# Gate projection of a diffusion block: four gate blocks as seven products of half-size blocks instead of eight, with sums formed by Pool and VectorE

## The chip, the cores and the metric

The kernel runs on one NeuronCore of one Trainium2 chip. The metric is device time in microseconds (us) from the first to the last instruction of one execution. The kernel before has a median of 869.41 us over 3 runs (869.04 to 870.44). The execution that the profile describes was another one: it took 872.89 us, of which the instructions span 871.1 us.

## What is computed

One layer of a hybrid transformer block on 512 latent tokens and 256 context tokens of width 1024, all in float32. The part that matters here is the merge of four branches by sigmoid gates, cut from the reference:

```python
aq, ak, av, fu, cq, ck, cv, gq, gfw, gbw, gi, gg, gate = jnp.split(h @ w_in, IN_SPLITS, axis=-1)
...
def merge_branches(branches, gate, w_branch, w_out):
    gates = jnp.split(jax.nn.sigmoid(gate), N_BRANCH, axis=-1)
    merged = gates[0] * (branches[0] @ w_branch[0])
    for b in range(1, N_BRANCH):
        merged = merged + gates[b] * (branches[b] @ w_branch[b])
    return merged @ w_out
```

`gate` is `h` (512 x 1024) times the last 4096 columns of `w_in`: four branches of 1024 columns. `branches[b]` has 256 columns. After it come the output projection, a second norm, and a group-limited top-2 mixture of 16 experts.

## The kernel before

Everything lies transposed for this stage: `hT` holds h with its 1024 features on 8 slices (`KD`) of 128 partitions, by 512 tokens. The gate stage has 32 steps (`gate_steps`), one for each block of 128 output features: branch order 3, 1, 0, 2, two halves of 512 features each, four blocks in a half. The weights of four steps (a half) come as one load into one of three ring slots (`ring`, 8 slices of `w_in` and 2 of `w_branch`, each 512 columns wide).

A gate step is `gate_rows` on PE (the tensor engine): 8 matmuls of 128x128 by 512 tokens into one bank of `ps` (the accumulator memory), the gate logits, and 2 more into the next bank, the branch's projection. Then ACT takes `tanh` of half the logits (`tanh`, L1350), DVE forms `(tanh + 1) * projection` (`gated`, L1702), and POOL adds it to `merged` (L2218), for the steps from 8 on. Every matmul goes through the helper `mm` (L588) and every transpose through `turn` (L591), so that PE's rows in the profile all have one of these two lines.

The order is written out by hand, one instruction stream for each engine, and the streams meet only at semaphores. PE runs what it is given strictly in order. Steps 0 to 7 lie ahead of attention. Steps 8 to 23 lie under attention: it has 16 units `u` (branch A, full attention over 6 key tiles, units 0 to 7; branch C, windowed with 4 or 5 key tiles, units 8 to 15), and each unit is, on PE,

```python
                turn_probs(u)
                gate_rows(8 + u, 0, 2)
                if u + 1 < NU:
                    scores(u + 1)
                probs_v(u)
                ...
                gate_rows(8 + u, 2, KD)
                if u >= 2 and u % 2 == 0:
                    mod_sum(u // 2 - 1)
```

and on DVE, in this order: `pt_copy(u)` (copies a part of the turned probabilities), `softmax(u + 1)` (row maxima L1764, then the scaling of the exponentials L1776, which waits for ACT's exponentials L1400), `mod_partial` (one sixteenth of the conditioning product, L1666 and L1670, 4 instructions), `gated(8 + u)`. Steps 24 to 31 come behind attention, with two broadcasts through PE (`mcast`), and two small products for the router (`zc_mm`, `zrow_ready`) between them. The output projection `w_out` follows.

POOL has nothing to do under attention but the adds into `merged`. SP issues the loads.

Of the kernel before, what the change touches and what calls it, by code (L numbers as in the profile page):

```python
# [17 lines left out]
P = 128  # L18
D = 1024
KD = D // P  # L20
# [71 lines left out]
def gate_bank(g):  # L92

    if 7 <= g <= 24:
        return 6, 1
    return (0 if g % 2 else 6), 2

# [61 lines left out]
def build(nc, A, out):  # L159
    ctx = ExitStack()  # L160
    with ctx:
# [3 lines left out]
        def sem(name):  # L165
            return ctx.enter_context(nc.semaphore(name))
# [95 lines left out]
        gtmp = region(R_HC + 1024, 2, SEQ)  # L262
        m2bc = region(R1, D)
# [54 lines left out]
        sort_ready, mod_out, mod_back = sem("sort_ready"), sem("mod_out"), sem("mod_back")  # L318
# [20 lines left out]
        gate_mm, th_ready, gm_ready, merged_add = sem("gate_mm"), sem("th_ready"), sem("gm_ready"), sem("merged_add")  # L339
        mod_ready, mcast_ready, mbc_mm, mbc_ready = sem("mod_ready"), sem("mcast_ready"), sem("mbc_mm"), sem("mbc_ready")  # L340
        wo_mm, wo_add, ssq2, xn2_done, x2T_mm, h2T_act, h2T_dve = (
            sem("wo_mm"), sem("wo_add"), sem("ssq2"), sem("xn2_done"), sem("x2T_mm"), sem("h2T_act"), sem("h2T_dve"))
        rt_mm, rt_exp, gate_ready, z_ready, zc_mm, zrow_ready, zp_mm, zp_ready, tokc_mm = sem("rt_mm"), sem("rt_exp"), sem("gate_ready"), sem("z_ready"), sem("zc_mm"), sem("zrow_ready"), sem("zp_mm"), sem("zp_ready"), sem("tokc_mm")
# [25 lines left out]
        def used_value(n):  # L369

            return n // RING + 1
# [13 lines left out]
        def extra_rounds(eng, body):  # L385

            eng.wait_ge(route_ready, 1)
# [45 lines left out]
        def _(sp):  # L433
# [95 lines left out]
            def load_expert(q, e):  # L529
                load_hidden(q, e)  # L530
                load_output(q, e)
# [6 lines left out]
            load_expert(0, 0)  # L538
# [4 lines left out]
            sp.wait_ge(ring_used[(N_OUT - 1) % RING], used_value(N_OUT - 1))  # L543
            load_expert(1, 1)
# [11 lines left out]
            sp.wait_ge(sort_ready, 1)  # L556
# [29 lines left out]
        def _(pe):  # L586
# [215 lines left out]

            def turn_y(ft, bank):
# [153 lines left out]
            for g in range(24, 32):  # L957
                if g in (26, 28):

                    pe.wait_ge(mcast_ready, (g - 26) // 2 + 1)  # L960
                    for k in range(KD):
                        last = mm(ps[:, 4 + k // 4, (k % 4) * P:(k % 4 + 1) * P], mcast[:, k, :], ident, True, True)
                    last.then_inc(mbc_mm, 1)
                if g == 30:

                    pe.wait_ge(mbc_ready, 2)
                    for k in range(KD):
                        last = mm(ps[0:1, 5, 0:NE], modc[:, 3 * KD + k, 0:1], rw[:, k, :], k == 0, k == KD - 1)
                    last.then_inc(zc_mm, 1)
                if g == 31:  # L970

                    pe.wait_ge(zrow_ready, 1)
                    mm(ps[:, 5, 32:32 + NE], const("ones")[0:1, :], zrow[0:1, :], True, True).then_inc(zc_mm, 1)
                gate(g)
# [233 lines left out]
        def _(act):  # L1208
# [193 lines left out]

            exp_scores(0)
            tanh(7)
            for u, (br, j, t) in enumerate(units):
                pt_copy(u)
                if u + 1 < NU:
                    exp_scores(u + 1)
                act.wait_ge(pv_done, u + 1)
                copy(yT[:, br, j, t * P:(t + 1) * P], ps[:, 4, 0:P]).then_inc(y_copied, 1)  # L1410
                tanh(8 + u)

            for g in range(24, 32):
                tanh(g)

                if g in (26, 28):
                    i = (g - 26) // 2
                    act.wait_ge(mbc_mm, i + 1)
                    copy((m2bc, m5bc)[i], ps[:, 4:6, :].rearrange("p a b -> p (a b)")).then_inc(mbc_ready, 1)
# [71 lines left out]
        def _(dve):  # L1491
# [205 lines left out]
            def gated(g):  # L1697
                b, half, j, n = gates[g]
                dve.wait_ge(th_ready, g + 1)
                if g >= 10:  # L1700
                    dve.wait_ge(merged_add, g - 9)
                V.scalar_tensor_tensor(merged[:, half * 4 + j, :] if g < 8 else gtmp[:, g % 2, :], th[:, g % 2, :], 1.0,  # L1702
                                       ps[:, gate_bank(g)[0] + 1, :], ALU.add, ALU.mult).then_inc(gm_ready, 1)

# [89 lines left out]
            for g in range(24, 32):  # L1794
                if g == 27:
                    dve.wait_ge(mbc_mm, 1)
                    dve.wait_ge(mbc_ready, 1)
                    V.tensor_copy(mcast, modc[:, 40:48, 0:1].broadcast_to([P, KD, P])).then_inc(mcast_ready, 1)
                if g == 29:
                    V.memset(rwA[:, :, NE:32], 0.0)  # L1800
                    V.tensor_tensor(rwA[:, :, 0:NE], rw[:, :, :], A2[:, :].unsqueeze(2).broadcast_to([P, KD, NE]), ALU.mult)
                    V.tensor_reduce(fold4, ident.rearrange("p (q c) -> p c q", q=4)[:, 0:NE, :], AX.X, ALU.add)
                if g == 31:
                    dve.wait_ge(zc_mm, 1)
                    V.tensor_copy(zrow[0:1, :], ps[0:1, 5, 0:NE]).then_inc(zrow_ready, 1)
                gated(g)
# [204 lines left out]
            def place_columns():  # L2011
# [9 lines left out]
                V.tensor_copy(eid, eidf).then_inc(sort_ready, 1)  # L2021
# [146 lines left out]
        def _(pool):  # L2168
# [45 lines left out]
            for g in range(8, 32):  # L2214
                b, half, j, n = gates[g]
                ft = half * 4 + j
                pool.wait_ge(gm_ready, g + 1)
                G.tensor_tensor(merged[:, ft, :], merged[:, ft, :], gtmp[:, g % 2, :], ALU.add).then_inc(merged_add, 1)  # L2218
# [151 lines left out]
```

## Time and profile before

| | |
|---|---|
| median of 3 runs | 869.41 us |
| the profiled execution | 872.89 us (span 871.1 us) |
| PE busy | 816.0 us, 94% of the span |
| DVE busy | 380.6 us, 44% |
| ACT busy | 193.4 us, 22% |
| POOL busy | 115.4 us, 13% |
| share of PE in the chain that ended last | 91% |
| gate steps 8 to 23, under attention | 341.3 to 548.0 us |
| gate steps 24 to 31, behind it | 548.0 to 624.8 us |

An engine's busy time is the time in which it works on any instruction. The chain that ended last is followed back from the last instruction: what stands on it sets the time. Each float32 matmul appears as two records of one instruction, and PE overlaps them, so the length printed for one matmul says less than the distance between two that follow each other.

### The profile page before, as it was taken

The page shows a single profiled execution, that of the slowest core. Times are in us where ns is not written, and L with a number is a line of the kernel's source. Part 1 is how long each engine was busy: PE and PEld are TensorE (multiplying, and loading weights), DVE is VectorE, ACT ScalarE, POOL GpSimd, SP SyncE. Part 2 cuts the span into 40 slices and gives each one's busy share as a digit, 9 for nine tenths or more (in the row PEclk, how much of TensorE's full clock was granted, in tenths as well). Part 3 has the DMA queues.
Part 4 walks back from the last instruction along what each step waited for, and adds up shares of the span by engine and source line. Part 5 has one row for each costly group of instructions (what it writes and reads, how often), then busy time and mean ns, then how long its engine had stood idle before and what let it go on. Part 6 is the DMA issues. An engine that isn't in the chain of part 4 may idle for free.

```text
span 871.1 us, 9726 instructions
## 1 busy us (share of the span) xinstructions
PE 816.0 (94%) x3765; PEld 422.8 (49%) x3765; DVE 380.6 (44%) x845; ACT 193.4 (22%) x404; POOL 115.4 (13%) x103
## 2 busy tenths in 40 slices
PE   4999999999999999999999999999999668999994
PEld 2445465654664545555555555454344334344441
DVE  3219654576254433665666666110022664322221
ACT  4121156300010113322332322010013211111220
POOL 1000000000036710101011001111100012112212
PEclk9899999999999999999999999999999869999998
DMA  8962020210043305316153262832221579999934
GB/s 310 370 208 73 24 97 1 75 48 2 1 148 118 122 0 196 111 57 218 58 183 122 60 207 60 204 139 81 103 90 73 217 276 417 330 383 392 326 87 60
DMA packets 52070, 131.71 MB, mean 151 GB/s; under 512 B 8587, under 2 KB 9308, under 8 KB 47922
## 3 DMA queue, kind: packets, MB, share of 16 engines
q1 hardware_dynamic: 47698, 120.52, 38.6%
q0 software_dynamic: 3744, 8.40, 4.3%
q10 hardware_dynamic: 576, 2.10, 0.6%
q8 instruction: 32, 0.52, 0.2%
q14 instruction: 20, 0.16, 0.1%
HBM read 124.70 MB, written 10.49 MB: 155 GB/s over the span
## 4 chain that ended last, share of the span: by engine, by line
PE 91%; DMA 3%; DVE 2%; ACT 1%; issue 1%; POOL 0%; SPq 0%; POOLq 0%; DVEq 0%; ACTq 0%
PE ps L588 85%; PE ps L591 6%; DMA arena<-xd,tok_of 1%; DMA out<-arena,half_of 1%; ACT arena L1261 1%; DMA arena<-in_x 0%; DVE arena L2046 0%; ACT arena L1229 0%; DVE arena L1530 0%; POOL out L2244 0%; DVE arena L1581 0%; POOL stat L2183 0%; ACT arena L1454 0%; DVE arena L1920 0%; DVE arena L1525 0%
## 5 line engine op out<-in xcount | busy, mean ns | idle before, releaser
L588 PE MATMUL ps<-arena 128*128 128x512 f32 (+10 forms) x3002 | 733.5, 449 | 16.4 <-DVE arena L1889 4.5
L588 PEld LDWEIGHTS ps<-arena 128*128 128x128 f32 (+5 forms) x3002 | 338.6, 163 | 364.9 <-issue 346.4
L1261 ACT ACTIVATE arena<-ps 128x512 f32<-128x512 f32 (+5 forms) x132 | 55.6, 446 | 216.4 <-PE ps L588 129.7
L591 PE MATMUL ps<-tab,arena 128*128 128x128 f32 x436 | 62.7, 288 | 12.2 <-DVE arena L1530 7.1
L1702 DVE SCALAR_TENSOR_TENSOR arena<-arena,ps 128x512 f32<-128x512 f32 x32 | 22.0, 687 | 119.0 <-ACT arena L1350 118.8
L591 PEld LDWEIGHTS ps<-tab,arena 128*128 128x128 f32 x436 | 52.7, 149 | 39.7 <-issue 31.4
L2218 POOL TENSOR_TENSOR arena<-arena 128x512 f32<-128x512 f32 x24 | 30.5, 1272 | 282.5 <-DVE arena L1702 282.5
L2183 POOL TENSOR_TENSOR stat<-stat,mhalf 128x1 f32<-128x1 f32 (+2 forms) x20 | 23.2, 1162 | 317.8 <-DVE stat L1505 257.8
L1350 ACT ACTIVATE arena<-ps 128x512 f32<-128x512 f32 x32 | 19.1, 598 | 201.6 <-PE ps L588 201.6
L1670 DVE SCALAR_TENSOR_TENSOR arena<-arena,cond 128x512 f32<-128x512 f32 x56 | 42.6, 760 | 2.3 <-PE ps L591 0.6
L1764 DVE TENSOR_REDUCE stat<-ps 128x1 f32<-128x768 f32 (+2 forms) x32 | 27.4, 856 | 24.8 <-PE ps L588 24.3
L2063 DVE TENSOR_TENSOR arena<-arena,ps 128x256 f32<-128x256 f32 x12 | 5.1, 421 | 69.0 <-ACT arena L1464 69.0
L1581 DVE RECIPROCAL arena<-arena 128x256 f32<-128x256 f32 (+1 forms) x14 | 34.1, 2438 | 0.5
L1400 ACT ACTIVATE arena<-ps,stat 128x768 f32<-128x768 f32 (+2 forms) x32 | 26.0, 812 | 30.0 <-DVE stat L1769 29.5
L1648 DVE SCALAR_TENSOR_TENSOR arena<-arena,edec,ps 128x64 f32<-128x64 f32 x92 | 18.2, 275 | 15.1 <-PE ps L588 15.1
L2053 DVE SCALAR_TENSOR_TENSOR arena<-ps,gate_of,arena 128x1024 f32<-128x1024 f32 x10 | 12.8, 1284 | 26.5 <-PE ps L588 26.5
L588 PEld LDWEIGHTS ps<-tab,arena 128*128 128x128 f32 (+1 forms) x164 | 20.6, 189 | 7.4 <-issue 6.9
L2237 POOL DMA_INDIRECT out<-arena,tok_of x10 | 16.0, 1602 | 57.0 <-DVE arena L2053 57.0
L1454 ACT ACTIVATE arena<-ps,cols 128x128 f32<-128x128 f32 x48 | 18.1, 457 | 21.5 <-PE ps L591 21.5
L2231 POOL DMA_INDIRECT arena<-xd,tok_of x12 | 13.0, 1080 | 72.9 <-issue 43.8
L1464 ACT ACTIVATE arena<-ps 128x256 f32<-128x256 f32 x12 | 4.6, 384 | 81.0 <-PE ps L588 81.0
L588 PE MATMUL ps<-tab,arena 128*128 128x1 f32 (+3 forms) x164 | 20.1, 253 | 0.4
(184 smaller groups left out, 377.6 us busy)
## 6 DMA issues: line engine op xcount, KB each, us to landing
arena<-in_moe_w SPq DMA_DIRECT2D x32, 1024.0 KB, 14.2
arena<-in_w_in SPq DMA_DIRECT2D x12, 2048.0 KB, 8.8
arena<-in_mod_w SPq DMA_DIRECT2D x16, 1024.0 KB, 5.2
arena<-in_moe_w SPq DMA_DIRECT2D x32, 512.0 KB, 14.8
arena<-in_mod_w SPq DMA_DIRECT2D x4, 2048.0 KB, 16.3
arena<-in_w_out SPq DMA_DIRECT2D x2, 2048.0 KB, 12.2
arena<-in_x SPq DMA_DIRECT2D x4, 512.0 KB, 5.5
arena<-in_w_in SPq DMA_DIRECT2D x2, 1024.0 KB, 17.7
```

Of the source, the lines that this page charges most:

```text
L588: return nc.tensor.matmul(o, l, r, start=start, stop=stop, skip_group_check=True)
L591: return nc.tensor.transpose(o, i, ident[0:n, 0:n])
L1261: return A_(o, i, ACT.Copy)
L1350: A_(th[:, g % 2, :], ps[:, gate_bank(g)[0], :], ACT.Tanh, scale=0.5).then_inc(th_ready, 1)
L1400: A_(Pr[:, a, 0:w], S[:, lo:lo + w], ACT.Exp, bias=stat[:, b3:b3 + 1], scale=SCALE, accum_out=stat[:, b3 + 1:b3 + 2]).then_inc(p_ready, 1)
L1581: link(V.reciprocal(e, e))
L1648: V.scalar_tensor_tensor(H[:, 2 * d + pair, state_slot(i + 1), :], H[:, 2 * d + pair, state_slot(i), :], edec[:, t, 2 * d + pair, j:j + 1] ...
L1670: last = V.scalar_tensor_tensor(acc, modw[:, k, :], cond[:, k, 0:1], acc, ALU.mult, ALU.add)
L1702: V.scalar_tensor_tensor(merged[:, half * 4 + j, :] if g < 8 else gtmp[:, g % 2, :], th[:, g % 2, :], 1.0, ps[:, gate_bank(g)[0] + 1, :], ...
L1764: link(V.tensor_reduce(stat[:, b3:b3 + 1], S[:, lo:lo + w], AX.X, ALU.max))
L2183: G.tensor_tensor(o, o, mhalf[:, 0:o.shape[1]], ALU.pow).then_inc(root_done, 1)
L2218: G.tensor_tensor(merged[:, ft, :], merged[:, ft, :], gtmp[:, g % 2, :], ALU.add).then_inc(merged_add, 1)
```

## The change

The steps 8 to 31 are done four at a time (six "chunks" `c`, the weights of one ring slot each). The product of 1024 features by (512 output features x 512 tokens) is cut in halves along all three of its sides, and the eight products of half-size blocks are replaced by seven (Strassen's scheme, in Winograd's form). Their operands are in part sums of blocks:

- POOL forms four sums of blocks of `hT` once (`Tsum`), and for each chunk four sums of weight blocks (`Ssum`, and two in place in the ring slot), each 128 x 1024.
- PE's work in a chunk is a list of 11 fills of one bank each (`FILLS`): seven products `P` (4 parts of 2 passes over 256 tokens; a part is 2 matmuls of 256 columns) and four branch projections `b` (2 parts of one 512-column matmul). That is 36 parts, 9 for each unit of attention.
- DVE takes each product out of its bank into running sums (`take_product`; P5 needs two instructions, the others one). The logits of four steps come out of the sums two steps at a time (`pair_th`), ACT takes the tanh of a pair in one instruction of 1024 columns in place (`tanh_pair`), and DVE and POOL finish as before (`gated_of`, `merged_add`).
- Under attention (chunks 0 to 3) the fills use banks 6 and 7 in turn, so that a fill can start only when DVE has read the fill two places before it. Behind attention (chunks 4 and 5) four banks are used.
- Two other moves: the small router product's wait (`zrow`) now has 8 parts of gate work between question and answer, and the load of expert 0 is issued after the gate stage, not ahead of its last two chunks, since `Tsum` lies where it lands. `sort_ready` is folded into `route_ready`.

In the diff, cut:

```diff
+PLAIN_GATES = 8
+CHUNKS = 6
+FILLS = [("P", 1), ("P", 2), ("P", 6), ("P", 7), ("P", 5), ("P", 3), ("b", 0), ("b", 1), ("P", 4), ("b", 2), ("b", 3)]
+PARTS = [(i, sub) for i, (kind, _) in enumerate(FILLS) for sub in range(4 if kind == "P" else 2)]
+def fill_bank(c, i):
+    f = len(FILLS) * c + i
+    return 6 + f % 2 if c < 4 else (6, 7, 0, 1)[f % 4]
...
+            def gate_parts(c, first, end):
...
+                for i, sub in PARTS[first:end]:
...
+                        held = bank_before(c, i)
...
+                        elif held[1][0] == "P":
+                            pe.wait_ge(product_read, products_read(held[0], held[1][1]))
+                        else:
+                            pe.wait_ge(gm_ready, PLAIN_GATES + 4 * held[0] + held[1][1] + 1)
+                    if kind == "P":
+                        m, k0 = sub // 2, 2 * (sub % 2)
+                        for k in range(k0, k0 + 2):
+                            last = mm(ps[:, bank, m * HW:(m + 1) * HW], left[x][:, k, m * P:(m + 1) * P], right[x][:, k, :],
+                                      k == 0, k == HK - 1)
...
             for u in range(NU):
                 turn_probs(u)
-                gate_rows(8 + u, 0, 2)
+                gate_parts(u // 4, 9 * (u % 4), 9 * (u % 4) + 2)
                 if u + 1 < NU:
                     scores(u + 1)
                 probs_v(u)
...
-                gate_rows(8 + u, 2, KD)
+                gate_parts(u // 4, 9 * (u % 4) + 2, 9 * (u % 4) + 9)
...
+            def take_product(c, p):
+                dve.wait_ge(gate_mm, fills_done(c, "P", p))
...
+                elif p == 5:
...
+                    V.tensor_tensor(second[:, :, HW:CW], tb2, x2, ALU.add)
+                    last = V.tensor_tensor(ta, ta, x, ALU.add)
...
+                last.then_inc(product_read, 1)
...
             for u in range(NU):
+                c, place = u // 4, u % 4
                 pt_copy(u)
+                if place == 3:
+                    gated_of(c, 1)
                 if u + 1 < NU:
                     softmax(u + 1)
+                if place < 3:
+                    take_product(c, (1, 6, 5)[place])
                 mod_partial(u // 2, u % 2)
-                gated(8 + u)
+                take_product(c, (2, 7, 3, 4)[place])
+                if place == 2:
+                    gated_of(c, 0)
+                if place == 3:
+                    gated_of(c, 2)
+                    gated_of(c, 3)
...
+            def sums_of(c):
...
+                if c:
+                    pool.wait_ge(gate_mm, fills_done(c - 1, "P", 5))
...
+                G.tensor_tensor(S1, A21, A22, ALU.add).then_inc(sum_ready, 1)
+                pool.wait_ge(sum_ready, sums_ready(c, "S1"))
+                G.tensor_tensor(S2, S1, A11, ALU.subtract).then_inc(sum_ready, 1)
+                G.tensor_tensor(A21, A11, A21, ALU.subtract).then_inc(sum_ready, 1)
...
+            for c in range(CHUNKS):
+                last_sum_of(c)
+                if c + 1 < CHUNKS:
+                    sums_of(c + 1)
```

The places of the new order on which most hangs are the third and the fourth unit of a chunk. Each row is one instruction, or several alike (x). In the changed kernel L632 is a matmul and L635 a transpose. This is PE from the start of unit 2 to the end of its gate work:

```order
L635 MATMUL ps<-tab,arena 128x128 [waits ps_ready]
L635 MATMUL ps<-tab,arena 128x128 x5
L632 MATMUL ps<-arena 128x256 x4
L632 MATMUL ps<-arena 128x512 [waits pt_dve,pt_act]
L632 MATMUL ps<-arena 128x512
L632 MATMUL ps<-arena 128x256 x2
L632 MATMUL ps<-arena 64x128 [waits y_copied,pt_dve,pt_act]
L632 MATMUL ps<-arena 128x256 [waits product_read,sum_ready]
L632 MATMUL ps<-arena 128x256 x7
L632 MATMUL ps<-arena 128x512 [waits product_read]
L632 MATMUL ps<-arena 128x512 [waits product_read]
```

The four 128x256 rows are the end of P5; then scores and probabilities; then P3, projection 0 (which waits until P5 is read), and the first half of projection 1 (which waits until P3 is read). Before, this stretch had one gate step, whose only waits were on the tanh and the gated product of the step before it.

This is DVE in a third unit of a chunk, from the scaling of the probabilities on (L1900), in the changed kernel:

```order
L1900 TENSOR_SCALAR arena<-arena,stat 128x512 [waits dve_step]
L1821 TENSOR_TENSOR arena<-arena,ps 128x2x256 [waits merged_add,product_read,gate_mm]
L1822 TENSOR_TENSOR gain<-gain,ps 128x512
L1756 TENSOR_SCALAR arena<-arena,cond 128x512 [waits macc_mm,mod_in0]
L1760 SCALAR_TENSOR_TENSOR arena<-arena,cond 128x512 [waits dve_step] x3
L1824 TENSOR_TENSOR arena<-gain,ps 128x2x256 [waits product_read,gate_mm]
L1798 SCALAR_TENSOR_TENSOR arena<-arena,ps 128x512 [waits gate_mm,th_ready]
```

Taking P5 (L1821, L1822) and P3 (L1824) stand on both sides of the conditioning product (L1756, L1760). Before, only L1666 and L1670, the same conditioning product, and L1702 stood there.

And POOL over one chunk, before one row and now five:

```order
L2218 TENSOR_TENSOR arena<-arena 128x512 [waits gm_ready] x24
...
L2386 TENSOR_TENSOR arena<-arena 128x4x256 [waits sum_ready,gate_mm]
L2375 TENSOR_TENSOR arena<-arena 128x1024 [waits gate_mm,ring_in1]
L2377 TENSOR_TENSOR arena<-arena 128x1024 [waits sum_ready]
L2378 TENSOR_TENSOR arena<-arena 128x4x256
L2404 TENSOR_TENSOR arena<-arena 128x512 [waits gm_ready] x4
```

L2386 is the fourth sum of the running chunk, and L2375 to L2378 the first three of the next one, whose wait is on the end of P5.

## Rows read from the trace of the kernel before

**Rows 1.** The page: engines' busy time; the chain that ended last.

```profile
PE 816.0 (94%) x3765; PEld 422.8 (49%) x3765; DVE 380.6 (44%) x845; ACT 193.4 (22%) x404; POOL 115.4 (13%) x103
...
PE 91%; DMA 3%; DVE 2%; ACT 1%; issue 1%; POOL 0%; SPq 0%; POOLq 0%; DVEq 0%; ACTq 0%
```

**Rows 2.** Timeline of ACT beside the projections: start, length, what (ends of PE's groups).

```profile
85.35 0.45 ACT L1261 ACTIVATE arena<-ps 128x128 f32<-128x128 f32 x2 [3.40 <-PE ps L588]
...
88.80 0.45 ACT L1261 ACTIVATE arena<-ps 128x128 f32<-128x128 f32 x2 [3.01 <-PE ps L588]
...
95.67 0.38 ACT L1261 ACTIVATE arena<-ps 128x256 f32<-128x256 f32 x1 [6.42 <-PE ps L588]
```

**Rows 3.** Timeline, two units of branch A: start, length, engine, line, what.

```profile
376.12 0.48 DVE L1666 TENSOR_SCALAR arena<-arena,cond 128x512 f32<-128x512 f32 x1
...
376.64 2.33 DVE L1670 SCALAR_TENSOR_TENSOR arena<-arena,cond 128x512 f32<-128x512 f32 x3
...
381.25 1.51 PE L591 MATMUL ps<-tab,arena 128*128 128x128 f32 x12
...
386.02 0.96 DVE L1764 TENSOR_REDUCE stat<-ps 128x1 f32<-128x768 f32 x1 [2.80 <-PE ps L588]
...
389.48 0.62 DVE L1776 TENSOR_SCALAR arena<-arena,stat 128x768 f32<-128x768 f32 x1
...
390.01 3.10 DVE L1670 SCALAR_TENSOR_TENSOR arena<-arena,cond 128x512 f32<-128x512 f32 x4
...
394.65 0.52 PE L591 MATMUL ps<-tab,arena 128*128 128x128 f32 x3
```

**Rows 4.** Timeline, branch C, five-tile units 8 and 9.

```profile
448.43 1.06 PE L591 MATMUL ps<-tab,arena 128*128 128x128 f32 x8
...
458.30 0.48 DVE L1666 TENSOR_SCALAR arena<-arena,cond 128x512 f32<-128x512 f32 x1
...
461.23 1.29 PE L591 MATMUL ps<-tab,arena 128*128 128x128 f32 x10
...
471.32 3.11 DVE L1670 SCALAR_TENSOR_TENSOR arena<-arena,cond 128x512 f32<-128x512 f32 x4
```

**Rows 5.** Timeline, branch C, units 10 and 11.

```profile
473.65 1.25 PE L591 MATMUL ps<-tab,arena 128*128 128x128 f32 x10
...
482.40 0.48 DVE L1666 TENSOR_SCALAR arena<-arena,cond 128x512 f32<-128x512 f32 x1
...
486.64 1.07 PE L591 MATMUL ps<-tab,arena 128*128 128x128 f32 x8
...
495.20 3.11 DVE L1670 SCALAR_TENSOR_TENSOR arena<-arena,cond 128x512 f32<-128x512 f32 x4
...
498.74 1.06 PE L591 MATMUL ps<-tab,arena 128*128 128x128 f32 x8
```

**Rows 6.** Timeline, DVE beside POOL during the rotary stage.

```profile
274.37 0.69 DVE L1702 SCALAR_TENSOR_TENSOR arena<-arena,ps 128x512 f32<-128x512 f32 x1 [1.43 <-ACT arena L1350]
...
274.97 1.75 DVE L1727 TENSOR_TENSOR arena<-arena 128x768 f32<-128x768 f32 x1
...
277.65 0.99 POOL L2208 TENSOR_TENSOR arena<-arena 128x384 f32<-128x384 f32 x1
...
277.75 0.93 DVE L1505 TENSOR_SCALAR stat<-stat 128x12 f32<-128x12 f32 x1
```

**Rows 7.** Groups by line and form: busy us, mean ns.

```profile
L1731 DVE TENSOR_TENSOR arena<-arena,gain 128x768 f32<-128x768 f32 x6 | 5.7, 957 | 0.2
...
L2218 POOL TENSOR_TENSOR arena<-arena 128x512 f32<-128x512 f32 x24 | 30.5, 1272 | 282.5 <-DVE arena L1702 282.5
...
L2204 POOL TENSOR_TENSOR arena<-arena,rope 128x384 f32<-128x384 f32 x4 | 4.0, 990 | 8.3 <-DVE arena L1731 8.3
```

**Rows 8.** Timeline, PE's wait ahead of the last gate step.

```profile
615.32 0.39 PE L588 MATMUL ps<-arena,tab 1*128 1x16 f32 x2 [1.48 <-DVE arena L1805]
```

**Rows 9.** Windows near a wait of PE: busy by engine, then granted clock.

```profile
746.00:748.00 2.00, 1.53 (x3) 0.81 (x4) 0.21 (x3) 0.00 (x0) 0.22 (x1) 0.77 1.00 389
```

More of the change, by code:

```diff
@@ L262, in build @@
         gtmp = region(R_HC + 1024, 2, SEQ)
+        HK, HW = KD // 2, CW // 2
+        Tsum = {1: region(R_G + 3584, HK, HW), 2: region(R_G + 4608, HK, HW), 4: region(R_G + 5632, HK, HW),
+                3: hT[:, 0:HK, HW:CW]}
+        Ssum = [[region((R1 + 4096 if c < CHUNKS - 1 else R1 + 2048) + a * HK * HW, HK, HW) for a in range(2)] for c in range(CHUNKS)]
+        pair_th = [region(R_HC + a * 2 * SEQ, 2, SEQ) for a in range(2)]
+        ta, tb = gain12[:, 0:8, :].rearrange("p a b -> p (a b)"), region(R_G + 10752, SEQ)
         m2bc = region(R1, D)
@@ L801, in gate @@
                 gate_rows(g, 0, KD)
+            def gate_parts(c, first, end):
+                b, _, _, n = gates[PLAIN_GATES + 4 * c]
+                w = ring[:, n % RING]
+                left = {1: w[:, 0:HK, 0:HW], 2: w[:, HK:KD, 0:HW], 3: w[:, HK:KD, 0:HW], 4: w[:, HK:KD, HW:CW],
+                        5: Ssum[c][0], 6: Ssum[c][1], 7: w[:, 0:HK, HW:CW]}
+                right = {1: hT[:, 0:HK, 0:HW], 2: hT[:, HK:KD, 0:HW], 3: hT[:, HK:KD, HW:CW], 4: Tsum[4],
+                         5: Tsum[1], 6: Tsum[2], 7: Tsum[3]}
+                for i, sub in PARTS[first:end]:
+                    kind, x = FILLS[i]
+                    bank = fill_bank(c, i)
+                    if sub == 0:
+                        if (kind, x) == ("P", 1):
+                            pe.wait_ge(ring_in[n % RING], ring_value(n))
+                        if kind == "P" and x in (3, 5, 6, 7):
+                            pe.wait_ge(sum_ready, sums_ready(c, {3: "S4", 5: "S1", 6: "S2", 7: "S3"}[x]))
+                        if c == 0 and kind == "P" and x in (4, 7):
+                            pe.wait_ge(sum_ready, sums_ready(0, {4: "T4", 7: "T3"}[x]))
+                        held = bank_before(c, i)
+                        if held is None:
+                            pe.wait_ge(th_ready, PLAIN_GATES)
+                            pe.wait_ge(gm_ready, PLAIN_GATES)
+                        elif held[1][0] == "P":
[7 more added lines that the diff above has]
+                                      k == 0, k == HK - 1)
+                    else:
+                        last = mm(ps[:, bank, :], w[:, KD + sub, x * P:(x + 1) * P], yT[:, b, sub, :], sub == 0, sub == 1)
+                    if sub == (3 if kind == "P" else 1):
+                        last.then_inc(gate_mm, 1)
+                if end == len(PARTS):
+                    pe.wait_ge(gate_mm, fills_done(c, "b", 3))
+                    nc.tensor.sem_inc(ring_used[n % RING], 1)
@@ L1401, in exp_scores, with tanh_pair @@
                        accum_out=stat[:, b3 + 1:b3 + 2]).then_inc(p_ready, 1)
+            def tanh_pair(c, pair):
+                act.wait_ge(product_read, products_read(c, (3, 4)[pair]))
+                x = pair_th[pair].rearrange("p j n -> p (j n)")
+                A_(x, x, ACT.Tanh, scale=0.5).then_inc(th_ready, 1)
             exp_scores(0)
@@ new lines, in _ @@
+            G.tensor_tensor(Tsum[2], B22, Tsum[1], ALU.subtract).then_inc(sum_ready, 1)
+            sums_of(0)
+            pool.wait_ge(sum_ready, sums_ready(0, "T2"))
+            G.tensor_tensor(Tsum[4], Tsum[2], B21, ALU.subtract).then_inc(sum_ready, 1)
+            pool.wait_ge(gate_mm, PLAIN_GATES)
+            G.tensor_tensor(Tsum[3], B22, B12, ALU.subtract).then_inc(sum_ready, 1)
+            for c in range(CHUNKS):
+                last_sum_of(c)
+                if c + 1 < CHUNKS:
+                    sums_of(c + 1)
+                for j in range(4):
+                    ft = gates[PLAIN_GATES + 4 * c][1] * 4 + j
+                    pool.wait_ge(gm_ready, PLAIN_GATES + 4 * c + j + 1)
+                    G.tensor_tensor(merged[:, ft, :], merged[:, ft, :], pair_th[j // 2][:, j % 2, :], ALU.add).then_inc(merged_add, 1)
```

165 lines of the change are left out of this document (116 added, 49 removed).

## The prediction

> **What bounds the kernel now.** I read the page first, for the engine that is never idle. PE is busy for 94% of the span and makes 91% of the chain that ended last [rows 1]: less work for PE is less time, as long as nobody else takes its place. Then the timeline of one unit of attention, for the spare time of the others. Time t below runs from the first transpose of a unit on PE. In the unit that begins at 381.25, DVE can start the softmax of the next unit at t = 4.8 (386.02), since the scores come only then. It ends it at 8.8 (390.01), ends the conditioning product (`mod_partial`) at 11.9, and PE begins the next unit at 13.4 (394.65) [rows 3]. So DVE's idle time lies in the wrong places: between the probability copies and t = 4.8, and after 11.9. Work that is put behind the softmax comes late in the unit, and if PE needs its result in the same unit, PE waits.
>
> **The gain on PE.** One matmul is two records. From the ends of three groups [rows 2]: 8 matmuls of 256 columns take 88.80 - 85.35 = 3.45 us, 0.216 us a record; 8 of 512 columns take 95.67 - 88.80 = 6.87 us, 0.429 a record. Halving the columns halves the time, and the weight loads stay hidden. Four gate steps before are 80 records of 512 columns, 34.35 us. A chunk now is 7 products x 8 matmuls x 2 = 112 records of 256 columns, 24.2 us, and 16 of 512, 6.9 us, together 31.0. That is 3.3 us less for each of six chunks, **20.0 us**. PE's wait of 1.48 us ahead of the last gate step [rows 8] goes too, since 8 parts (6.9 us) now stand between the router product and its use. Gain: **21.5 us**, 13.3 of it under attention.
>
> **What DVE adds.** A take is one 512-column instruction with a source in PSUM. The gated product (L1702), of the same size with the same two sources, took 0.69 us, also beside POOL [rows 6]. Eight such instructions a chunk are 5.5 us, 33 us in all. Behind attention, where DVE does little, they are hidden: each product takes PE 3.45 us, and four banks rotate, so nothing waits. I cost chunks 4 and 5 at nothing; the cover is that three products of PE time lie between a fill and the next use of its bank. ACT's tanh is as much work as before, in fewer instructions.
>
> Under attention two banks rotate. A part is 0.86 us, and the second run of parts in a unit starts where the last 16 records (6.87 us) started before.
>
> Third unit, branch A. That start is t = 13.4 - 6.87 = 6.5. P3 (4 parts) and projection 0 (2 parts) would end at 11.7, when projection 1 needs the bank of P3. DVE: softmax until 8.8, P5 1.4, the even unit's conditioning product 2.85 (376.12 to 378.97) [rows 3], P3 0.7, so 13.75. PE waits **2.05 us** by this alone, most of it since P3 is taken behind the conditioning product.
>
> Fourth unit, branch A. The last projection needs P4's bank at 6.5 + 5 parts = 10.8. DVE: 8.8 + 3.1 (the odd unit's product [rows 3]) + 0.7 = 12.6. PE waits **1.8 us**.
>
> Branch C, third unit: its length is 12.99 (473.65 to 486.64), less some 0.8 for `mod_sum` at its end, so the second run starts at 5.3 and the bank is needed at 10.5; softmax ends at 8.75 (482.40) [rows 5], DVE is done at 13.7: **3.2 us**. Fourth unit (486.64 to 498.74): needed at 9.5, there at 8.56 + 3.1 + 0.7 = 12.4: **2.9 us**, but not in unit 15, which has no next softmax. First unit: softmax over 5 tiles ends at 9.9 (458.30), P1 read at 10.6, needed at 10.3: 0.3. Second unit: softmax ends at 10.1 (471.32), P6 read at 10.8, needed at 9.85: 1.0 [rows 4].
>
> Sum: 3.85 for each of chunks 0 and 1, 7.4 for chunk 2, 4.5 for chunk 3, **19.6 us**. This eats the gain by itself.
>
> **What POOL adds, and where it collides.** POOL's add of 384 columns takes 0.99 us and of 512 columns 1.27 [rows 7], so 2.2 ns a column: a sum of 1024 columns is an estimated 2.4 us. Do DVE and POOL disturb each other? DVE's L1727, two SBUF sources, took 1.75 us beside POOL's adds [rows 6], where L1731 of the same form takes 0.96 [rows 7]. An instruction on 12 elements (L1505) lasted 0.93 us from 277.75: it ended at 278.68, just as POOL's add did (277.65 + 0.99 = 278.64) [rows 6]. So such DVE instructions stand still until POOL's running instruction ends. The one with a PSUM source was not held.
>
> The next chunk's three sums wait for P5, done at t = 3.0 of the third unit. They run from 3.2 to about 11, right across the softmax. Its two scalings (L1776, 0.62 us, SBUF to SBUF [rows 3]) are wanted at 7.1 and 8.2. The second sum holds the first until 8.1; the third sum then slips in and holds the other until about 11.2. The softmax ends at 11.8 in place of 8.8, and everything behind it, P3's take too, is **3.0 us** later, in each of four chunks: 12.0. In the first unit of branch C the fourth sum (behind P2, t = 10.5) meets the conditioning product's start and holds it 2.4 us. DVE is then done at 10.6 + 2.4 + 2.85 + 0.7 = 16.5, which is 4.3 into the next unit; the copies end at 4.9, and the scores wanted at 3.0 wait **1.9 us**, twice: 3.8. I take 35.4 us of waits so far.
>
> No row shows a one-element instruction (the negated maximum) beside POOL. If it's held as the 12-element one was, each third unit loses about 1.0 more, 4 us in all; if not, nothing. I take the middle, 2.0. The Trainium skill (Advanced Engine Details and Errata, VectorE Performance Modes) says that the second VectorE port to SBUF is shared with GpSimd and that two-port instructions and GpSimd's block each other; it asks of a two-port instruction a largest dimension that is even, or odd and above one, so one element would not be held. The trace agrees on the hold (0.93 us for 12 elements); by the page the time would be 2 us below my sum.
>
> The first sums (`Tsum`, chunk 0) have from the end of the rotary stage to 341 us; POOL has nothing else, so nothing. Expert 0's load moves behind the gates, some 75 us before its use; nothing.
>
> **Sum.** -21.5 + 35.4 + 2.0 = +15.9, so 888.8 for the profiled execution of 872.9, and, taken off the median of 869.4 in the same way, **885.3 us**.
>
> **The rivals.**
>
> *No hold that matters.* If POOL's sums slip between DVE's instructions, or give way, waits are 19.6 against a gain of 21.5: -1.9, 867.5 us. This is the case on the other side. Its place is the third unit; it decides when the slip there is under some 0.5 us a chunk instead of 3.0. For it: POOL stood idle for 282 us ahead of its 24 adds [rows 7]. Against it: rows 6. Chance 0.17, of which 0.05 is within 0.2%.
>
> *The whole gain.* If DVE's takes come in time, -21.5, 848 us. Rows 3 and 5 speak against it: the take of P3 is behind the softmax and the conditioning product, whatever POOL does. Chance 0.08.
>
> *PE's clock falls as well.* In the third units PE would wait for more than 3 us in a row. Near 746 us it stood for some 2 us, and the granted clock of the next stretch was 0.77 in the mean of 2 us [rows 9], 1.2 GHz in part of it. If the clock stays at 1.2 GHz after each such wait for as long as the wait was, some 3.3 us, half of that is lost, 1.7 us, 4 times: 892 us. Chance 0.15.
>
> *The products don't halve.* If a record of 256 columns cost 0.25 with ever new weights, PE would lose 672 x 0.034 = 23 us of the gain where it doesn't wait. Rows 2 show ever new weights at 0.216. Chance 0.05.
>
> **How the numbers follow.** The forecast has 0.55. Low end: no hold, less 1.5 for the waits' own error, 866. High end: the clock case with all small instructions held, 896. A measurement can tell about 0.2% (1.7 us). Faster: 0.08 + 0.12 = 0.20; same 0.05; slower 0.55 + 0.15 + 0.05 = 0.75.
>
> **What would show it.** PE's waits ahead of matmuls under attention, before almost none, should sum to 30 to 40 us, released by DVE's takes (P3, P4, P5), longest in the third unit of a chunk, none behind attention. L1776's counterpart should last 1.2 us and more in third units, its usual 0.62 elsewhere. Chunks 4 and 5 should take 62 us of PE time. If the scalings keep their length beside POOL's sums, the second half of the sum is wrong; if PE does not wait for P3's take, the first is.

## The result, and the profile after

The changed kernel takes 887.47 us (median of 4 executions, 886.53 to 892.69) where the kernel before, run beside it, takes 869.92 (4 executions, 869.04 to 872.01): **1.021 times as long, 95% interval 1.017 to 1.026**. Its profiled execution took 886.68 us with a span of 884.9. The forecast was 885.3, slower.

The page of the changed kernel (engines' busy time, the chain that ended last, and the line of the matmuls), which answers to [rows 1]:

```profile
PE 800.9 (91%) x4053; PEld 477.1 (54%) x4053; DVE 428.2 (48%) x893; ACT 192.2 (22%) x392; POOL 183.5 (21%) x131
...
PE 79%; DVE 10%; DMA 4%; issue 3%; ACT 2%; SPq 0%; POOL 0%; POOLq 0%; DVEq 0%; ACTq 0%
...
L632 PE MATMUL ps<-arena 128*128 128x512 f32 (+10 forms) x3290 | 717.1, 418 | 46.8 <-DVE gain L1822 12.4
```

PE works 15 us less than before, and yet the kernel is 14 us longer: PE's share of the chain went from 91% to 79%, and VectorE has 10% of it. Idle time ahead of matmuls was 16.4 us before, by the same line of the page of the kernel before, and is 46.8 now:

```profile
L588 PE MATMUL ps<-arena 128*128 128x512 f32 (+10 forms) x3002 | 733.5, 449 | 16.4 <-DVE arena L1889 4.5
```

Where the waits are, from the list of waits of the changed kernel, PE's alone, 337 to 645 us (line waited for, us in total, times, longest):

```profile
PE ps L632 <- DVE gain L1822: 12.4, 4, 3.6
PE ps L632 <- DVE arena L1826: 8.2, 3, 3.2
PE ps L632 <- DVE arena L1824: 4.1, 3, 1.4
PE ps L632 <- DVE arena L1870: 1.9, 2, 1.0
PE ps L632 <- DVE gain L1815: 1.7, 2, 0.9
PE ps L632 <- DVE gain L1809: 0.5, 2, 0.2
```

All are takes (P5, P4, P3, P6, P1), 26.9 us, but for L1870, the probability copies. Before, the same list held 1.5 us for the router product and nothing for takes. Now the third unit of the first chunk, which answers to [rows 3] (timeline: start, length, engine, line, what, idle before):

```profile
365.20 1.47 PE L635 MATMUL ps<-tab,arena 128*128 128x128 f32 x12
...
368.54 2.35 POOL L2375 TENSOR_TENSOR arena<-arena 128x1024 f32<-128x1024 f32 x1 [13.42 <-PE ps L632]
...
370.98 2.35 POOL L2377 TENSOR_TENSOR arena<-arena 128x1024 f32<-128x1024 f32 x1
...
371.98 0.15 DVE L1893 TENSOR_SCALAR stat<-stat 128x1 f32<-128x1 f32 x1
...
372.34 1.40 DVE L1900 TENSOR_SCALAR arena<-arena,stat 128x768 f32<-128x768 f32 x1
373.29 2.66 POOL L2378 TENSOR_TENSOR arena<-arena 128x1024 f32<-128x1024 f32 x1
...
373.85 2.52 DVE L1900 TENSOR_SCALAR arena<-arena,stat 128x768 f32<-128x768 f32 x1
...
377.62 1.98 PE L632 MATMUL ps<-arena 128*128 128x512 f32 x4 [2.61 <-DVE gain L1822]
...
380.97 1.13 PE L632 MATMUL ps<-arena 128*128 128x512 f32 x2 [1.37 <-DVE arena L1824]
...
466.34 2.62 POOL L2386 TENSOR_TENSOR arena<-arena 128x1024 f32<-128x1024 f32 x1 [8.36 <-PE ps L632]
...
466.79 4.30 DVE L1760 SCALAR_TENSOR_TENSOR arena<-arena,cond 128x512 f32<-128x512 f32 x3
...
472.23 7.10 PE L632 MATMUL ps<-arena 64*128 64x256 f32 x48 [0.96 <-DVE arena L1870]
...
488.85 1.09 DVE L1898 TENSOR_TENSOR stat<-stat 128x1 f32<-128x1 f32 x1
```

The two scalings (L1900), 0.62 us each in [rows 3], last 1.40 and 2.52, and each ends 0.4 us after the sum that POOL was at (370.98 + 2.35 = 373.33; 373.29 + 2.66 = 375.95). The negated maximum at 371.98 keeps its 0.15 us in the middle of POOL's second sum. PE then stands twice, for P5 and for P3. The last four rows are from branch C: the fourth sum holds the conditioning product (three instructions, 4.30 us for 2.33), and the copies of the next unit come 0.96 us late; and in the third unit a sum of two single columns (L1898) takes 1.09 us, 0.15 otherwise.

The lengths of the units, from the first transpose of one to the first of the next, show what each place costs (us; unit 0 is the first of chunk 0; the last row is the kernel with P5, P1 and P6 early, told below):

| unit | 2 | 3 | 6 | 7 | 8 | 9 | 10 | 11 |
|---|---|---|---|---|---|---|---|---|
| before | 13.85 | 13.40 | 13.85 | 12.97 | 12.80 | 12.42 | 12.99 | 12.10 |
| changed | 17.54 | 14.96 | 17.55 | 15.20 | 12.46 | 13.75 | 17.85 | 18.05 |
| hardly any waits | 13.02 | 12.56 | 13.03 | 12.13 | 12.78 | 11.61 | 12.52 | 11.43 |

Units 0 and 1 went from 13.08 and 13.04 to 12.34 and 12.24: there the gain arrives whole. Behind attention too: steps 24 to 31 took 76.8 us, their counterpart takes 68.7 (572.98 to 641.65).

Unit 11 has more than a wait. The windows of the changed kernel (stretch, length, PE busy and records, granted clock, DMA share, GB/s); the last two are the gate stage and what lies behind it:

```profile
499.00:503.00 4.00, 4.00 (x19) 0.57 0.66 248
513.00:520.00 7.00, 5.88 (x13) 0.51 0.58 172
556.00:563.00 7.00, 5.34 (x16) 0.76 0.00 0
...
340.62:641.65 301.03, 271.10 (x1506) 0.98 0.32 105
641.65:884.90 243.25, 209.58 (x822) 0.94 0.72 260
```

The same two stretches of the kernel before:

```profile
341.28:624.80 283.52, 280.99 (x1219) 1.00 0.39 123
624.80:871.10 246.30, 214.26 (x822) 0.92 0.68 244
```

In the first three windows PE ran at 1.2 GHz for a part of the time. What that costs is (1 - clock) x length: 1.7 + 3.4 + 1.7 = 6.8 us. That counts some time in which PE stood idle anyway (it was busy for 5.88 of the second window's 7 us), so it is up to 0.6 us too much, and the work below as much too little. One fall is in the third unit of chunk 2 and runs into its fourth, the longest begins in that fourth unit, one is in the third unit of chunk 3; the third units of branch A have none. Before, the clock was 1.00 in the whole gate stage.

**The account.** PE's idle time in the gate stage is its length less PE's busy time: 301.03 - 271.10 = 29.9 us, where before had 283.52 - 280.99 = 2.5. Of the 17.5 us by which the stage grew, the idle time makes 27.4 and the clock 6.8, while PE's work at full clock fell by 16.7 (281.0 to 271.1 - 6.8 = 264.3). Behind the gates the profiled execution is 3.1 us shorter, although only the issue of expert 0's load is changed there; PE's idle time in that stretch is 33.7 us, 32.0 before. Its granted clock is 0.94 where it was 0.92, which is 5 us of 243; I read it as the luck of one execution. The stage also begins 0.7 us earlier, so the profiled execution as a whole grew by 17.5 - 3.1 - 0.7 = 13.8 us, and the medians by 17.6.

### The profile page after: what moved, and what is told of

Its sections match the earlier page's. It is cut to its first block, busy times and chain, and to the rows that moved or that the text cites. A ratio compares the mean times of both kernels' runs of the same rounds, so it can differ in the third digit from the quotient of the medians.

```text
span 884.9 us, 10405 instructions
## 1 busy us (share of the span) xinstructions
PE 800.9 (91%) x4053; PEld 477.1 (54%) x4053; DVE 428.2 (48%) x893; ACT 192.2 (22%) x392; POOL 183.5 (21%) x131
## 4 chain that ended last, share of the span: by engine, by line
PE 79%; DVE 10%; DMA 4%; issue 3%; ACT 2%; SPq 0%; POOL 0%; POOLq 0%; DVEq 0%; ACTq 0%
PE ps L632 74%; PE ps L635 5%; DVE arena L1760 2%; DMA arena<-in_mod_w 2%; DVE stat L1888 2%; DMA arena<-xd,tok_of 1%; DVE arena L1900 1%; DMA out<-arena,half_of 1%; ACT arena L1346 1%; DVE ps L1887 0%; ACT arena L1485 0%; DVE stat L1898 0%; DVE arena L2193 0%; DVE arena L1821 0%; DVE stat L1890 0%
## 5 line engine op out<-in xcount | busy, mean ns | idle before, releaser
L632 PE MATMUL ps<-arena 128*128 128x512 f32 (+10 forms) x3290 | 717.1, 418 | 46.8 <-DVE gain L1822 12.4
L632 PEld LDWEIGHTS ps<-arena 128*128 128x128 f32 (+5 forms) x3290 | 391.7, 165 | 328.6 <-issue 260.5
L1346 ACT ACTIVATE arena<-ps 128x512 f32<-128x512 f32 (+5 forms) x132 | 55.8, 446 | 283.5 <-PE ps L632 151.9
L635 PEld LDWEIGHTS ps<-tab,arena 128*128 128x128 f32 x436 | 53.8, 152 | 37.3 <-issue 28.8
L635 PE MATMUL ps<-tab,arena 128*128 128x128 f32 x436 | 63.9, 291 | 11.0 <-DVE arena L1620 5.7
L1760 DVE SCALAR_TENSOR_TENSOR arena<-arena,cond 128x512 f32<-128x512 f32 x56 | 46.9, 837 | 1.7
L1888 DVE TENSOR_REDUCE stat<-ps 128x1 f32<-128x768 f32 (+2 forms) x32 | 27.4, 855 | 24.5 <-PE ps L632 24.0
L1492 ACT ACTIVATE arena<-arena 128x1024 f32<-128x1024 f32 x12 | 12.7, 1056 | 88.2 <-DVE arena L1824 58.5
L1798 DVE SCALAR_TENSOR_TENSOR arena<-arena,ps 128x512 f32<-128x512 f32 x24 | 16.5, 687 | 28.0 <-PE ps L632 14.5
L2375 POOL TENSOR_TENSOR arena<-arena 128x1024 f32<-128x1024 f32 x6 | 14.1, 2353 | 69.9 <-PE ps L632 69.9
L1900 DVE TENSOR_SCALAR arena<-arena,stat 128x768 f32<-128x768 f32 (+2 forms) x32 | 27.3, 853 | 1.1
L2386 POOL TENSOR_TENSOR arena<-arena 128x1024 f32<-128x1024 f32 x6 | 15.5, 2582 | 49.9 <-PE ps L632 49.9
L632 PEld LDWEIGHTS ps<-tab,arena 128*128 128x128 f32 (+1 forms) x164 | 20.8, 190 | 5.7 <-issue 5.0
## 6 DMA issues: line engine op xcount, KB each, us to landing
arena<-in_mod_w SPq DMA_DIRECT2D x4, 2048.0 KB, 16.4
```

The costliest lines, as they stand in the source:

```text
L632: return nc.tensor.matmul(o, l, r, start=start, stop=stop, skip_group_check=True)
L635: return nc.tensor.transpose(o, i, ident[0:n, 0:n])
L1346: return A_(o, i, ACT.Copy)
L1760: last = V.scalar_tensor_tensor(acc, modw[:, k, :], cond[:, k, 0:1], acc, ALU.mult, ALU.add)
L1798: V.scalar_tensor_tensor(x, x, 1.0, ps[:, fill_bank(c, FILLS.index(("b", j))), :], ALU.add, ALU.mult).then_inc(gm_ready, 1)
L1888: link(V.tensor_reduce(stat[:, b3:b3 + 1], S[:, lo:lo + w], AX.X, ALU.max))
```

## The experiments

Each is told by the same account of its gate stage, from windows like those above: length less PE's busy time is idle time; narrow windows give what the clock took; the rest is work at full clock. The kernel before had 870.46 us beside the first four of them and 869.07 beside the last three.

| kernel | time (median, us) | gate stage | PE idle | lost to clock | work |
|---|---|---|---|---|---|
| before | 869.9 | 283.5 | 2.5 | 0 | 281.0 |
| changed | 887.5 | 301.0 | 29.9 | 6.8 | 264.3 |
| sums later | 879.4 | 292.8 | 21.2 | 6.8 | 264.8 |
| takes earlier | 879.5 | 289.5 | 19.3 | 6.8 | 263.5 |
| both | 857.5 | 271.7 | 7.7 | 0 | 264.0 |
| both, P5 early | 855.0 | 267.9 | 4.9 | 0 | 262.9 |
| and P1, P6 early | 853.6 | 265.4 | 3.2 | 0 | 262.1 |
| changed, P5 early | 893.8 | 304.8 | 27.6 | 13.6 | 263.6 |

The theory: two causes make PE wait, takes that stand behind other VectorE work (19.6 us), and POOL's sums that hold VectorE (15.8 and up). The rival: one of them alone does it, or the waits have another source.

**Does POOL's add hold VectorE in this stage, and does that by itself cost time?** Into the kernel before, three adds of 128x1024 on POOL, in the third unit of each of the first three chunks:

```diff
+                if g < 22 and g % 4 == 2:
+                    pool.wait_ge(pt_mm, 2 * (g - 8) + 2)
+                    for a in range(3):
+                        G.tensor_tensor(region(R_G + 3584 + 1024 * a, D), xsum[0], xsum[1], ALU.add).then_inc(pool_step, 1)
```

> The kernel before, with three adds of 128 x 1024 put on POOL in units 2, 6 and 10 of attention, started when the unit's second transpose group is done; they write to space that nobody reads. No product is changed. Theory (hold): the two scalings of the probabilities in these units last about 1.4 and 2.5 us in place of 0.62, or 0.49 to 0.62 for branch C, one-element instructions with one tensor keep their 0.15 us, and since VectorE has about 1.5 us to spare at a unit's end and 1 us at the scores, the time stays within 1 us a unit of before: 870 to 873 us. Rival (VectorE is slowed only by something of the new kernel, such as its running sums): the scalings keep 0.62 us.

Measured: 870.65 us (10 executions), ratio 1.000 (0.998 to 1.002), as expected. Its timeline, in the first such unit and, the last two rows, in the third; then those two instructions in the kernel before:

```profile
368.59 7.29 POOL L2221 TENSOR_TENSOR arena<-arena 128x1024 f32<-128x1024 f32 x3
...
371.50 0.15 DVE L1769 TENSOR_SCALAR stat<-stat 128x1 f32<-128x1 f32 x1
...
372.91 0.77 DVE L1776 TENSOR_SCALAR arena<-arena,stat 128x768 f32<-128x768 f32 x1
...
373.96 2.33 DVE L1776 TENSOR_SCALAR arena<-arena,stat 128x768 f32<-128x768 f32 x1
...
478.86 0.83 DVE L1774 TENSOR_TENSOR stat<-stat 128x1 f32<-128x1 f32 x1
...
479.92 2.34 DVE L1776 TENSOR_SCALAR arena<-arena,stat 128x512 f32<-128x512 f32 x1
```

```profile
480.49 0.15 DVE L1774 TENSOR_TENSOR stat<-stat 128x1 f32<-128x1 f32 x1
...
481.99 0.49 DVE L1776 TENSOR_SCALAR arena<-arena,stat 128x512 f32<-128x512 f32 x1
```

The hold is there (0.62 us became 0.77 and 2.33; 0.49 became 2.34; the sum of two single columns, L1774, 0.15 became 0.83; the negated maximum, L1769, kept its 0.15), with nothing of the change in the kernel, and it costs nothing: the kernel before had slack behind the softmax. So a hold by itself need not be a loss. What it costs with takes behind it, the next run shows.

**The sums later.** In the changed kernel, the next chunk's first two sums wait for the first gated product of the third unit in place of P5's end, the third sum goes behind the four merging adds, and the fourth waits until P2 is read:

```diff
+                    pool.wait_ge(gm_ready, PLAIN_GATES + 4 * (c - 1) + 1)
...
-                G.tensor_tensor(A21, A11, A21, ALU.subtract).then_inc(sum_ready, 1)
+                if c == 0:
+                    third_sum_of(c)
...
+                pool.wait_ge(product_read, products_read(c, 2))
...
+                if c + 1 < CHUNKS:
+                    third_sum_of(c + 1)
```

> The changed kernel with POOL's sums moved out of the way of VectorE's two-operand work: the next chunk's first two sums start only when VectorE has ended its work of the third unit (first gated product), the third sum stands behind the four adds, the fourth sum waits until P2 is read. VectorE's order is as in the change. Theory (a held VectorE instruction costs what POOL's instruction lasts): the scalings of the probabilities in third units fall back to 0.62 us, the waits of PE that remain are the 19.6 us of the order of takes alone, so about 16 us less than the change: 871 us (868 to 874). Rival (POOL's sums are late for PE or merely take bandwidth, the hold does not matter): no less than 884 us.

Measured: 879.39 us (8 executions, 874.79 to 885.10), 1.010 (1.007 to 1.014). Between the two expectations. Its third unit (timeline), then its windows:

```profile
369.20 0.62 DVE L1900 TENSOR_SCALAR arena<-arena,stat 128x768 f32<-128x768 f32 x1
370.25 0.62 DVE L1900 TENSOR_SCALAR arena<-arena,stat 128x768 f32<-128x768 f32 x1
...
372.12 1.98 PE L632 MATMUL ps<-arena 128*128 128x512 f32 x4 [0.26 <-DVE gain L1822]
...
375.48 1.13 PE L632 MATMUL ps<-arena 128*128 128x512 f32 x2 [1.37 <-DVE arena L1824]
...
377.25 2.64 PE L635 MATMUL ps<-tab,arena 128*128 128x128 f32 x12
...
552.44 6.08 DVE L1760 SCALAR_TENSOR_TENSOR arena<-arena,cond 128x512 f32<-128x512 f32 x4
```

```profile
376.00:382.00 6.00, 6.00 (x28) 0.72 0.53 176
```

The scalings have their 0.62 us back and the wait on P5 fell from 2.61 to 0.26, so the hold was real. It did not go everywhere: in the last fourth unit POOL's second sum and the add behind it now meet the conditioning product (L1760, 6.08 us; 3.10 in [rows 3]), and PE waits 1.37 us for P4, where the change had no wait. The waits that remain came out as expected (20.2 us on takes for 19.6), but PE's idle time fell by only 8.8 us and not by 16, since the hold had cost less than forecast. And the clock, which the expectation left out, still fell three times, for the same 6.8 us, once right here, behind waits of no more than 0.26 and 1.37 us (the 12 transposes took 2.64 us; 1.47 to 1.51 otherwise).

**The takes earlier.** POOL's sums as in the change, but P3 and P4 are taken ahead of the conditioning product:

```diff
+                if place >= 2:
+                    take_product(c, (3, 4)[place - 2])
                 mod_partial(u // 2, u % 2)
-                take_product(c, (2, 7, 3, 4)[place])
+                if place < 2:
+                    take_product(c, (2, 7)[place])
```

> The changed kernel with one edit on VectorE: in the third and fourth unit of a chunk the products P3 and P4 are taken ahead of the conditioning product, not behind it. POOL as in the change, so the hold stays. Theory (PE waits for the late takes): PE's wait for P3 shrinks by the 2.85 us of the conditioning product in each of 4 third units, and its wait for P4 goes in 3 fourth units (1.8, 1.8 and 2.9 us): 18 us less, 869 us (866 to 872). Rival (the order of takes is not what PE waits for, only the hold is): 882 us or more.

Measured: 879.51 us (7 executions, 875.30 to 881.45), 1.009 (1.006 to 1.013). Again between the two expectations. From its list of waits:

```profile
PE ps L632 <- DVE gain L1822: 12.5, 4, 3.6
PE ps L632 <- DVE arena L1798: 1.4, 2, 0.8
```

The waits on P3 and P4 (12.3 us, where 18 were expected to go) are gone, 1.8 us of new ones have come (1.4 of it on gated products, L1798, the rest on the conditioning product), and those on P5, behind the held softmax, are untouched. The clock again takes 6.8 us. Idle time fell by 10.7.

**Both edits together.**

> Both edits at once: sums out of the way, and P3 and P4 taken ahead of the conditioning product. Theory: only the waits of the first two units of branch C remain (about 1.3 us in each of two chunks), so nearly the whole gain on PE of 21.5 us appears: 851 us (849 to 855). Rival (something else, such as the tensor engine's clock or the weight loads of half-size products, holds PE back): above 858 us.

Measured: 857.50 us (5 executions, 856.58 to 858.96), **0.985 (0.981 to 0.988) of the kernel before**. Its list of waits:

```profile
PE ps L632 <- DVE gain L1822: 2.8, 4, 1.1
PE ps L632 <- DVE gain L1815: 1.8, 2, 0.9
PE ps L632 <- DVE arena L1798: 1.4, 2, 0.8
```

Each edit alone took 8 us off the changed kernel, and together they take 30. The table says how: idle time falls by 8.8, by 10.7, and by 22.2 together, 2.7 more than the sum; the other 6.8 us are the clock, which stays up (1.00 from 340 to 540 us) only when both are gone. Nor is 857.5 the 851 that was expected (the rival's 858 it isn't either): 7.7 us of idle time was left. The expectation had 2.6 for the first two units of branch C; it left out the waits on P5 (2.8) and those that the earlier takes bring (1.8, as above).

**P5 ahead of the softmax, where VectorE is idle.** On top of both:

```diff
+                if place == 2:
+                    take_product(c, 5)
                 if u + 1 < NU:
                     softmax(u + 1)
-                if place < 3:
-                    take_product(c, (1, 6, 5)[place])
+                if place < 2:
+                    take_product(c, (1, 6)[place])
```

> Both edits, and the take of P5 stands ahead of the softmax in the third unit of a chunk, where VectorE is idle for 2.80 us (branch A) or 1.72 us (branch C). Theory (PE's time is its work plus the waits on takes): the four waits on this take, 2.8 us in all in the profile with both edits, go, and none takes their place; 857.5 - 2.8 = 854.7 (853.5 to 856). Rival: in branch C the take (1.3 us) pushes the softmax behind it and the wait comes back at the next scores or at P3: 857 to 858.

Measured: 855.00 us (6 executions), 0.983 (0.980 to 0.986): as expected. L1822 is gone from the list, idle time fell by 2.8. The intervals of this ratio and the one before overlap, so that the list and the table show the step, and the medians by themselves do not.

**P1 and P6 between the two scalings of the softmax**, besides, and no longer behind it:

```diff
+                    if a == 0 and u and (u - 1) % 4 < 2:
+                        take_product((u - 1) // 4, (1, 6)[(u - 1) % 4])
```

> As p5_before_softmax, and the takes of P1 and P6 stand between the two scalings of the softmax, in a gap of 0.28 us, so 0.8 us earlier. Theory: the waits on P1 (2 x 0.24) and P6 (2 x 0.88) go, 2.3 us less than p5_before_softmax, about 852.4 (851 to 854). Rival: the second scaling, now 0.4 us later, makes the transposes of the next unit wait: within 0.5 us of p5_before_softmax.

Measured: 853.58 us (6 executions), **0.981 (0.978 to 0.984)**, the best kernel of the study, 34 us under the change as it was made. The waits on P1 and P6 are gone from its list; two of 0.3 us on the copies (L1870) have come:

```profile
PE ps L632 <- DVE arena L1798: 1.4, 2, 0.8
PE ps L632 <- DVE arena L1870: 0.6, 2, 0.3
```

The step from 855.0 is less than the spread of its executions; only the gate stage (2.5 us shorter) shows it.

**The same edit of P5 in the changed kernel, alone.** Which wait ends last there?

> The changed kernel with one edit: P5 is taken ahead of the softmax. Pool's sums and the order of P3 and P4 are left as in the change. Theory (in a third unit the take of P3, behind scalings held by Pool and behind the conditioning product, is what ends last): the waits on P5 (12.4 us in four units) go from the list, but PE then stands before P3's take, which comes 1.3 us earlier than it did; 4 x 1.3 = 5 us less, 882 (880 to 884), with scalings still 1.4 and 2.5 us long and a wait on P3 of 2.6 us (A) and 3.6 us (C). Rival (the wait on P5 was the cost of its own): 12.4 us less and more of it if the clock stays up, 875 or under.

Measured: **893.76 us** (6 executions, 889.55 to 901.63), 1.030 (1.025 to 1.035), slower than the change. Neither expectation held. Its third unit:

```profile
366.85 2.36 POOL L2377 TENSOR_TENSOR arena<-arena 128x1024 f32<-128x1024 f32 x1 [13.42 <-PE ps L632]
...
367.34 0.68 DVE L1822 TENSOR_TENSOR gain<-gain,ps 128x512 f32<-128x512 f32 x1
...
378.09 1.55 PE L632 MATMUL ps<-arena 128*128 128x512 f32 x2 [3.07 <-DVE arena L1824]
```

and its windows:

```profile
376.00:387.00 11.00, 8.91 (x32) 0.69 0.30 97
440.00:447.00 7.00, 7.00 (x49) 0.76 0.26 102
496.00:507.00 11.00, 9.35 (x40) 0.69 0.30 97
515.00:520.00 5.00, 4.48 (x13) 0.66 0.64 210
558.00:569.00 11.00, 8.99 (x42) 0.69 0.00 0
```

The waiting behaved about as the theory says: P3's take ends last, the wait on P5 went over to it, and idle time fell, if only by 2.3 us for the expected 5. But a wait of 2.61 and one of 1.37 us with 1.98 us of work between them have become one of 3.07, and in branch C one of 4.05 (expected: 2.6 and 3.6). The clock now falls in or just behind all four third units and once in a fourth (515 to 520), and costs 3.4 + 1.7 + 3.4 + 1.7 + 3.4 = 13.6 us in place of 6.8. PE waits less, and the kernel is longer. That it is the length of the single wait which brings the clock down is not shown.

## Why the prediction was right, and what in it was wrong

The sign was right, and so were the mechanisms of the forecast: PE has less work, stands before late takes, and POOL's sums hold VectorE. The size was close (885.3 against 887.5, inside the range; +15.9 against +13.8 in the profiled execution), but by luck: it came out of errors that cancel. Term by term, against the gate stage of the profiled execution:

- **Gain on PE, 20.0 forecast, 16.7 measured.** Work at full clock fell from 281.0 to 264.3. A record of 256 columns costs what [rows 2] say: units 0 and 1 are 0.74 and 0.80 us shorter for a forecast of 0.83, and steps 24 to 31 are 8.1 shorter for 8.2. In the kernels with fewer waits the gain is 17.0 to 18.9. What is missing grows with the number of waits: by the lists PE waits on VectorE 16 times in the first two changed kernels of the table, 13, 11, 7 and 5 in the next four, and 13 in the last. A line through the seven values of work gives an estimated 0.2 us a wait and 261.3 without any, a gain of 19.7. That each wait costs PE a restart is my reading, and no run shows it by itself. The rival by which the products don't halve is out.
- **Waits by the order of the takes, 19.6 forecast, 18.8 measured.** The kernel with the sums out of the way has 21.2 us of idle time, 20.2 of it on takes by its list (9.6 on P4, 5.5 on P3, 2.8 on P5, 1.8 on P6, 0.5 on P1). Of these the 1.37 us on P4 in the last fourth unit are a remnant of the hold, as told above, and the forecast had rightly no wait there. Place by place: A third 2.05 forecast, 0.26 + 1.37 measured; A fourth 1.8, measured 2.14 and 2.8; C third 3.2, measured 1.15 + 1.38; C fourth 2.9, measured 3.24; C second 1.0, measured 0.88; C first 0.3, measured 0.24. The third units came out smaller and the fourth larger, and the sum stands.
- **POOL's hold, 15.8 forecast and 2.0 for one-element instructions; 10.1 measured**: 8.8 of idle time by moving the sums, and the 1.37 that this left in the last fourth unit. This is the term that was mis-sized, in both of its places. In the third units it was 12.0 and 2.0, and cost 8.2. The softmax of the third unit of branch A ends at t = 11.2 and not 11.8, 2.4 us late and not 3.0: POOL's third sum ends at 10.8 where I had 11.2, and the scaling ends 0.4 us behind it where I had 0.6. The waits on P5 and P3 there are 2.61 + 1.37 in the change and 0.26 + 1.37 without the sums, so 2.4 us of hold each; the same in the third unit of chunk 2; in that of chunk 3 it is 1.1 (3.60 and no wait on P3, while PE ran at 1.2 GHz, against 1.14 + 1.37). And in the first unit of branch C the held conditioning product does run into the next unit, but costs a wait of 0.96 us (L1870) where I had 1.9. The negated maximum lost nothing.
- **The clock, 0 in the sum; 6.8 measured.** It was my rival with 0.15, and its price was 4 x 1.7 = 6.8. That the measured loss is the same is luck: I had one fall of 1.7 in each third unit; there are three, none of them in branch A, and half of the loss is in one that begins in a fourth unit. I had it as an alternative to the forecast; it is a part of what happened. To put it at nothing in the sum was an error, and it hid that the hold was put too high. It matters more than its size here, since it makes the two causes worth 30 us together and 8 each.
- **The router's wait** went, as forecast, and steps 24 to 31 have no wait on a take: the list of waits has none there.

So 15.9 - 7.7 (hold) + 3.3 (gain) + 6.8 (clock) - 0.8 (waits of the order) = 17.5 in the gate stage, which is what it grew by.

On the one-element instructions, the rule cited ahead speaks of two-port instructions. (The page's word there is the most major dimension that is not one, where I wrote the largest; for a single column it comes to the same.) L1893, one SBUF source, keeps its 0.15 us beside POOL (371.98). L1774 and its counterpart L1898, a sum of two such columns, do not: 0.83 and 1.09 us. The same page of the Trainium skill (Advanced Engine Details and Errata, GPSIMD Details) has the wider rule, that Pool shares an interface with VectorE and meets instructions in a two-port mode or with two SBUF inputs. The trace agrees with both halves, and I had cited the narrower one.

*The signs named ahead:* waits of 30 to 40 us under attention, released by takes, longest in third units: 28.8 by the list, 26.9 of it on takes, so just under; the longest, 3.60 us, are in third units. L1776's counterpart at 1.2 us or more in third units: 1.40, 2.52, 2.34. None behind attention: right. 62 us of PE time for chunks 4 and 5: steps 24 to 31 were 76.8 us before, of which 8 x 8.59 are the steps and 1.5 the router's wait, so other work is 6.6, and 68.7 - 6.6 is an estimated 62.1.

## What to carry to other kernels

Less arithmetic for the bounding engine is worth something only if every result it hands over is fetched in time: put each fetch where the fetching engine is idle (here ahead of the softmax), not behind its longest work, and put the helper's additions where nobody is queued behind what they hold. Two causes of waiting can be worth far more together than singly; so an edit that brings little alone is not refuted by that. And count waits with the clock that they cost: in one kernel here less waiting in all, in fewer and longer pieces, came with a lower clock and a longer time.

## What the runs showed of the hardware that I had not expected

- The mean granted clock goes with most of the spread between executions of one kernel. Of the changed kernel with P5 early, the execution of 889.55 us had a mean granted clock of 0.965 and that of 901.63 had 0.951; of the kernel with the sums later, 874.79 went with 0.973 and 885.10 with 0.962. A line fitted over the 52 executions of the changed kernel and the seven of the experiments, each against its kernel's mean, gives 0.7 us for each 0.001. Within the kernel with P5 early and both edits, whose clocks differ by 0.002, it does not show.
- The length of the wait ahead does not tell whether the clock falls. It fell to 1.2 GHz behind 0.26 and 1.37 us (sums later, first chunk), and stayed at 2.4 behind 2.61 and 1.37 in the same unit of the changed kernel. What decides is left open.
- The hold depends on the operands, not on the size: one element from one SBUF source 0.15 us beside a running POOL add, one element from two sources up to 1.09, a take of 512 columns with one source in PSUM its usual 0.68 (367.34 in the changed kernel with P5 early, inside the add that lasts from 366.85 to 369.21).
